# Order of rounding, loads and copies on ScalarE in the prefix scan of a streaming encoder

**Profile.** The page is one execution under the profiler, slowest core; times in us unless marked ns, Lnnn a source line. Parts: engine busy times, 40 slices in busy tenths (PEclk is TensorE's granted clock), DMA queues, the critical chain, the costliest instruction groups (busy, mean ns, idle before and its releaser), DMA issues.

```text
span 649.0 us, 12061 instructions; the slowest of 8 cores (629.3 to 649.0 us)
## 1 busy us (share of the span) xinstructions
PE 636.8 (98%) x4014; PEld 600.4 (93%) x4014; DVE 350.3 (54%) x688; ACT 286.9 (44%) x537; POOL 147.4 (23%) x98
## 2 busy tenths in 40 slices
PE   8999899999999999999999999999999999999996
PEld 7898688888999999999999997779999999999995
DVE  4889746774245588999997463505430133334101
ACT  5744446655335666666667564506111121111211
POOL 4022211110005333333554653602101000000000
PEclk9999979999988888888888999999999999999999
DMA  8971862120727556696555676667748698888721
GB/s 244 329 230 21 181 209 67 65 69 2 216 94 198 165 189 195 186 326 220 184 188 190 200 223 197 189 187 237 264 137 278 189 318 281 266 261 265 264 94 38
DMA packets 37550, 124.15 MB, mean 191 GB/s; under 512 B 7057, under 2 KB 7457, under 8 KB 37218
## 3 DMA queue, kind: packets, MB, share of 16 engines
q1 hardware_dynamic: 37490, 123.38, 61.0%
HBM read 121.96 MB, written 1.40 MB: 190 GB/s over the span
## 4 chain that ended last, share of the span: by engine, by line
PE 94%; DMA 3%; ACT 1%; issue 0%; DVE 0%; SPq 0%; DVEq 0%; ACTq 0%
PE banks L563 23%; PE banks L589 18%; PE banks L635 12%; PE banks L564 11%; PE banks L763 10%; PE banks L928 7%; PE banks L885 2%; PE banks L880 2%; PE banks L711 2%; DMA xk<-xpk 2%; DMA wfr<-w 1%; PE banks L752 1%; PE banks L779 1%; PE banks L791 1%; PE banks L756 1%; PE banks L947 1%
## 5 line engine op out<-in xcount | busy, mean ns | idle before, releaser
L563 PE MATMUL banks<-h,wh 128*128 128x420 f32 (+1 forms) x288 | 97.9, 399 | 0.0
L564 PE MATMUL banks<-h,wl 128*128 128x210 f32 (+1 forms) x352 | 96.5, 274 | 0.0
L589 PE MATMUL banks<-hf,raw 128*128 128x146 f32 x608 | 77.1, 287 | 0.0
L589 PEld LDWEIGHTS banks<-hf,raw 128*128 128x128 f32 x608 | 76.3, 189 | 0.0
L564 PEld LDWEIGHTS banks<-h,wl 128*128 128x128 f32 x352 | 75.4, 214 | 0.2 <-issue 0.2
L563 PEld LDWEIGHTS banks<-h,wh 128*128 128x128 f32 x288 | 59.3, 206 | 1.3 <-issue 0.2
L1736 POOL TENSOR_TENSOR wl<-raw,wh 128x1024 fp32r<-128x1024 f32 x13 | 36.0, 2772 | 96.4 <-ACT wh L1415 96.4
L563 PE MATMUL banks<-h,whx 128*128 128x420 f32 x160 | 55.8, 408 | 0.0
L1652 ACT ACTIVATE banks<-apad,vec_s 128x210 f32<-128x210 f32 (+1 forms) x44 | 22.0, 500 | 64.8 <-DVE apad L1018 64.8
L1415 ACT ACTIVATE wh<-raw 128x1024 fp32r<-128x1024 f32 x40 | 41.8, 1052 | 14.9 <-DMA raw<-w 9.5
L763 PE MATMUL banks<-wfh,xth 128*128 128x512 f32 x112 | 45.1, 403 | 0.1
(11 more groups left out here) (260 smaller groups left out, 1392.9 us busy)
## 6 DMA issues: line engine op xcount, KB each, us to landing
raw<-w SPq DMA_DIRECT2D x136, 512.0 KB, 4.8
rawx<-w SPq DMA_DIRECT2D x64, 512.0 KB, 4.7
wfr<-w SPq DMA_DIRECT2D x8, 512.0 KB, 11.5
xt<-xpt SPq DMA_DIRECT2D x7, 512.0 KB, 9.6
xk<-xpk SPq DMA_DIRECT2D x7, 512.0 KB, 5.8
lng_s<-lng SPq DMA_DIRECT2D x1, 1024.0 KB
lnb_s<-lnb SPq DMA_DIRECT2D x1, 1024.0 KB
x<-xin SPq DMA_DIRECT2D x2, 452.0 KB, 6.9
```

What stands on the lines that cost most here:

```text
L563: pe.matmul(bank[:, 0:2 * T], hi, rhs, start=first, stop=skip, skip_group_check=skip)
L564: return pe.matmul(bank[:, 0:T], lo, rhs[:, 0, :], start=False, stop=last or skip, skip_group_check=skip)
L589: mm = pe.matmul(bank[:, 0:T1], raw_unit(u)[:, k * P:(k + 1) * P], src[:, k, :], start=k == 0, stop=k == KD - 1)
```

**Starting point.**

| what | value |
|---|---|
| median of 2 runs | 651.31 us |
| profiled execution: its own time | 650.78 us |
| profiled execution: span of the slowest core (core 2) | 649.0 us |
| spans of the eight cores | 629.3 to 649.0 us |
| TensorE busy | 98% of the span |
| VectorE, ScalarE, GpSimd busy | 54%, 44%, 23% |
| core 2, 72 to 90 us: TensorE busy, granted clock, DMA share | 15.02 us of 18, 0.81, 0.98 |
| core 2, 90 to 174 us (rest of the scan): the same | 84.00 us of 84, 1.00, 0.27 |
| core 2: `ybf`, four copies on ScalarE | start 81.75 us, 1.46 us |
| core 2: TensorE's wait on `ybf` | 0.2 us, once |

**Computes.**

```python
h = rms_norm(x, norm_mix[layer])
proj = jnp.einsum('btd,de->bte', h, w_in)       # q, fz, i_in, g, p
log_f = jnp.logaddexp(jnp.log(lb), jnp.log1p(-lb) + jax.nn.log_sigmoid(fz))
k = (1.0 - lb) * jax.nn.sigmoid(-fz)
# per token: S_t = diag(f_t) S_{t-1} + k_t v_t^T,  o_t = S_t^T q_t
...
yb, pool_new = multiscale_pool(p, pool_hist, pos0, pool_w, pool_scale)
mix = jnp.einsum('bte,ed->btd', jnp.concatenate([o, yb], axis=-1), w_out)
```

**Change tried.** Three orders change. On the queue that issues loads, block n's token rows go ahead of its columns. On ScalarE, the rounding of block n + 1 goes from right behind its square to behind block n's exponentials, logarithm and keys; the four pooled copies of block 1 go ahead of the high part of that block's log gate. On VectorE, the low part of block n + 1 goes behind block n's log gate.

```diff
 def prefix(n):                                   # loads
+    if n >= 1:
+        sy.wait_ge(xksq, n)
+    sy.dma_start(xk[:, :], xpk_d[n]).then_inc(xk_loaded, 16)
     if n >= 2:
         sy.wait_ge(F_mm, n - 1)
         sy.wait_ge(I_mm, n - 1)
     sy.dma_start(xt[:, n % 2], xpt_d[n]).then_inc(xt_loaded[n % 2], 16)
-    if n >= 1:
-        sy.wait_ge(xksq, n)
-    sy.dma_start(xk[:, :], xpk_d[n]).then_inc(xk_loaded, 16)
...
                     tree(2 * n - 1)              # VectorE
-                    if n + 1 < NPRE:
-                        prefix_low(n + 1)
                     dve.wait_ge(l_ready, n + 1)
                     dve.scalar_tensor_tensor(et[:, :], zt[:, n % 2, :], 0.0, et[:, :], ALU.min, ALU.subtract)\
                         .then_inc(lf_ready, 1)
+                    if n + 1 < NPRE:
+                        prefix_low(n + 1)
...
                     if n + 1 < NPRE:             # ScalarE
                         prefix_square(n + 1)
-                        prefix_high(n + 1)
                     act.wait_ge(a_ready, n + 1)
                     act.activation(et[:, :], et[:, :], ACT.Exp).then_inc(e_ready, 1)
                     tree_exp(2 * n - 1)
...
                     act.activation(et[:, :], et[:, :], ACT.Ln, bias=1.0).then_inc(l_ready, 1)
                     if n:
                         prefix_keys(n - 1)
-                    act.wait_ge(lf_ready, n + 1)
-                    if n >= 2:
-                        act.wait_ge(D_mm, n)
-                    act.activation(lf[:, n % 2, 0, :], et[:, :], ACT.Copy).then_inc(lfh_ready, 1)
+                    if n + 1 < NPRE:
+                        prefix_high(n + 1)
                     if n == 1:
                         act.wait_ge(pool_mm, 1)
...
                             if i % 2:
                                 ins.then_inc(yb_out, 1)
+                    act.wait_ge(lf_ready, n + 1)
+                    if n >= 2:
+                        act.wait_ge(D_mm, n)
+                    act.activation(lf[:, n % 2, 0, :], et[:, :], ACT.Copy).then_inc(lfh_ready, 1)
```

**Outcome.** Run time went down by 1.3%.

The changed kernel's median is 652.12 us over 11 runs, the kernel before's 649.43 us over 10; the ratio on record is 0.9868, 95% interval 0.9809 to 0.9927. It can't be read without one fact: for the changed kernel it rests on two executions alone (640.50 and 642.01 us), in which no core was at a lowered clock, and executions of the kernel before of 648.25 to 653.57 us stand against them. The median moved the other way. So the ratio is first taken apart by clock.

A forecast was written before the change was run, and what follows sets the result against it. TensorE, busy for 98% of the span, was taken as the bound; a tree product about 2 us earlier plus part of the clock loss gave 2 to 4.5 us, say 3.3, hence 648 us, 80% range 643.5 to 652.5.

The forecast's parts named there:

- Everything later hangs on TensorE, so it reaches the end.: After the scan's second block: the 2 to 4.5 us saved there, say 3.3, carries through to the kernel's end.
- The loads swapped: Scan's second block: token rows arrive first, so their square starts about 1.2 us earlier; the columns then come near 76.1 us.
- No new wait, but under 1 us is left: Following blocks: rounding behind the keys leaves the low part ready near 101.8 us, needed at 102.53.
- The slower outcome that the prediction named: Margin missed in five blocks by a microsecond or two, clock falling at each: about 658 us; slower by over 2% 0.03.
- Some 2.1 us sooner: Scan's second block: earlier square and rounding off the path let the keys finish near 78.7 us, some 2.1 us sooner.
- over 1 us: Scan's second block: splitting TensorE's idle may remove part of the clock loss, over 1 us in the state product alone.

**Why the prediction was wrong, though its mechanism is real.**

**The outcome.** The prediction was 648 us, from 651.31, by 3.3 us saved in the prefix scan. The first comparison came out at a ratio of 0.9868, some 8.6 us of 649.43, below the predicted range. The main cause is TensorE's clock and not the work that the change saves: the two executions of the changed kernel on which the ratio rests (640.50 and 642.01 us) had no core that lost it (means of 0.987 to 0.999), its other nine had such cores and took 650.78 to 654.47 us, and in the kernel before's profiled execution six of eight cores went through the first feed-forward layer at a granted 0.81. That costs a core 15 us (288 to 290 us against 273 to 276 for the same stretch). In a second comparison, on a chip where hardly any core fell, the kernel before took 634.60 us and the changed one 639.30: ratio 1.008, interval 1.0064 to 1.0095. At equal clock the change costs 0.8%. Whether the new order also alters how often cores fall was not settled: 2 of 11 timed executions after had no fallen core, and of the kernel before only the profiled execution shows its cores, though none of its ten times is under 648.25 us.

**"Everything later hangs on TensorE, so it reaches the end."** This step failed for the measured ratio: it took the clock of the first feed-forward layer as given. The kernel before's profile already showed cores of 629 and 649 us in one execution, a scatter six times the forecast gain. A range of 9 us around the one level could not hold the other.

**The loads swapped, to have a block's token rows squared about 1.2 us earlier.** In the block that the prediction looked at the square did lose its wait for the rows (2.57 us on core 2). The cost of the swap lay in the first two loads, which the prediction passed over: a wait for block 0's square now stands ahead of block 1's columns, they are issued at 35.39 us instead of 18.89 on core 0, the weights of the pooled rows, the last of the core's own projections, queue behind them, and these projections end 1.8 us later (59.8 to 61.6 us, mean of eight cores). With the swap alone the kernel took 639.77 us against 637.30, a ratio of 1.0047.

**"No new wait, but under 1 us is left", of the later rounding in the following blocks.** The margin was worked out in block 2, and there it held. It was missed at three other places, told here by the step from one block's scaled gate to the next one's (means of eight cores). Ahead of block 1 nothing ran late before; with block 1's rounding behind block 0's exponentials TensorE waits up to 2.3 us for its low part (step 12.8 to 13.9 us). In blocks 3 and 4, which the prediction didn't look at separately, VectorE also makes the low parts of the gates' weights, ahead of the tree's exponents. It now waits for the late rounding first, so those exponents come late, ScalarE waits for them, and the next block's gate stands behind them: steps of 15.6 and 15.4 us became 18.2 and 17.2, of which 1.7 came back in the step after. With only those weight parts moved behind the tree, the steps were 15.8 and 15.4 and the ratio fell from 1.008 to 1.0049. The slower outcome that the prediction named, a margin missed in five blocks with the clock falling at each, was the right mechanism; it struck in three places, by 1.1 to 2.6 us.

**"Some 2.1 us sooner", and "over 1 us" of clock.** The mechanism is real: with the rounding behind the keys, the state product in block 1 lost its 2.78 us wait and its slow clock (2.05 to 1.05 us on core 2). The size of the saving was off, because the row was of the slowest core. Three of the eight cores waited 0.6 us at most at a time for the keys; there the step from block 1 to 2 was 15.7 to 15.8 us before. As a mean the step fell from 18.7 to 16.3 us in the first profiles, and from 16.9 to 16.2 on the other chip.

The clock term was off twice. The prediction's 2.05 and 0.89 us come from two different views; in the view of the first, the product a block later takes 1.05 us, so the slow clock cost it 1.0 us. And the clock was not gained but moved: on core 2 it was 0.50 from 81 to 87 us before, and 0.50 from 47 to 53 us after, where TensorE has waited for the weights behind the swapped loads. Near 47 us, 16 of 40 cores had such a stretch in the five profiles with swapped loads, and none of 24 cores in the three with the old order.

With the loads in the old order and the weight parts behind the tree, so that only the late rounding and the early copies of the pooled rows are left, the kernel took 635.98 us against 637.30 (ratio 0.9978, 0.9965 to 0.9991), about 1.4 us less where 3.3 were forecast. In its profile TensorE still waits 2.0 us (mean of eight cores) for the low part ahead of block 1. What the late rounding and the early copies each add to the 1.4 us was not separated.

**What to carry to other kernels.**

When an instruction is moved behind others on one engine, follow what stands behind its consumer on the *next* engine in every iteration, the irregular ones first: the time here was lost to weight parts in two of seven blocks, to the first block, and to one load ahead of the scan. A wait moved up the load queue held up what stood behind it here, weights that have nothing to do with the buffer it guards (1.8 us). And before a ratio of a per cent is put down to a change, compare cores at the same granted clock, and run the kernel before against itself.

**What was not expected of the hardware.**

Cores lost clock in pairs. In the profiles of the first comparison 0 with 1, 2 with 3 and 4 with 5 were at 0.81, both of a pair for the same length of about 160 us in the first feed-forward layer; one pair of a die fell while the other kept 1.00, and which pairs fell changed from one execution to the next. On the two chips of the later runs falls were rare: the kernel before ran at 632.85 to 636.15 us in 18 of 20 executions on one of them. What made falls common in the first comparison and rare later is not shown.

A subtraction on VectorE with both inputs in on-chip memory (128x1024, fp32) took 1.21 us with GpSimd idle, and 2.26 us at 122.88 us in the changed kernel, where GpSimd had begun to scale the next columns at 121.85 us (2.21 us, against 1.90 with no such neighbour). The Trainium skill's page "SBUF — State Buffer", section "Who interferes with whom", says that a VectorE instruction with two such inputs contends with a GpSimd instruction that reads the same memory; the trace agrees. Which of the two pays depended on the order: with the gates' weight parts behind the tree the same subtraction began at 117.53 us, 0.26 us ahead of GpSimd's scaling, and took 1.22 us, while the scaling, with more such VectorE work beside it, took 5.58. So a shift of a few microseconds alone added 1 us to the late chain of block 3.
